# Low and high parts in the sums of a stick-breaking attention, with rounding and buffer order moved around it

**Trace summary.** The page is one execution under the profiler, slowest core; times in us unless marked ns, Lnnn a source line. Parts: engine busy times, 40 slices in busy tenths (PEclk is TensorE's granted clock), DMA queues, the critical chain, the costliest instruction groups (busy, mean ns, idle before and its releaser), DMA issues.

```text
span 4004.2 us, 52979 instructions
## 1 busy us (share of the span) xinstructions
PE 3863.3 (96%) x21476; PEld 2937.7 (73%) x21476; DVE 2646.1 (66%) x3278; ACT 1914.6 (48%) x2722; POOL 581.4 (15%) x656
## 2 busy tenths in 40 slices
PE   7999999999999999999999889999999999999999
PEld 5776567787776567787753467888888888888887
DVE  3336876577236876534245572989889848898898
ACT  4326765423326765423336543544545645445454
POOL 0001111101002111201028851000001430000010
PEclk9999999999999999999999999999999989999999
DMA  4110100143111100022100011112112101111111
GB/s 171 61 45 24 23 1 1 64 182 113 54 52 36 23 1 1 22 108 71 55 32 1 4 43 57 59 53 74 43 53 74 43 32 53 64 53 43 68 59 64
DMA packets 56147, 208.31 MB, mean 52 GB/s; under 512 B 14560, under 2 KB 15200, under 8 KB 43872
## 3 DMA queue, kind: packets, MB, share of 16 engines
q1 hardware_dynamic: 41648, 150.25, 10.8%
q10 hardware_dynamic: 14256, 54.67, 3.8%
HBM read 188.12 MB, written 12.58 MB: 50 GB/s over the span
## 4 chain that ended last, share of the span: by engine, by line
PE 83%; DVE 9%; ACT 3%; issue 3%; POOL 1%; DMA 1%; SPq 0%; ACTq 0%; DVEq 0%; POOLq 0%
PE ps L1590 30%; PE ps L932 15%; PE ps L1299 3%; PE ps L1154 3%; PE ps L1156 3%; PE ps L1155 3%; PE ps L1022 2%; PE ps L1255 2%; PE ps L1352 2%; PE ps L1240 2%; PE ps L1341 1%; PE ps L1039 1%; PE ps L1270 1%; PE ps L988 1%; PE ps L1395 1%
## 5 line engine op out<-in xcount | busy, mean ns | idle before, releaser
L1590 PE MATMUL ps<-x_piece0hi,w_piece0hi 128*128 128x512 f32 x672 | 263.1, 391 | 0.0
L1590 PE MATMUL ps<-x_piece1hi,w_piece1hi 128*128 128x512 f32 x672 | 262.3, 390 | 0.2 <-DVE x_piece1lo L3219 0.2
L1590 PE MATMUL ps<-x_piece0lo,w_piece0hi 128*128 128x512 f32 x672 | 262.2, 390 | 0.0
L1590 PE MATMUL ps<-x_piece0hi,w_piece0lo 128*128 128x512 f32 x672 | 262.0, 390 | 0.0
L1590 PE MATMUL ps<-x_piece1lo,w_piece1hi 128*128 128x512 f32 x672 | 261.4, 389 | 0.0
L1590 PE MATMUL ps<-x_piece2hi,w_piece2lo 128*128 128x512 f32 x672 | 261.4, 389 | 0.0
L1590 PE MATMUL ps<-x_piece1hi,w_piece1lo 128*128 128x512 f32 x672 | 261.4, 389 | 0.0
L1590 PE MATMUL ps<-x_piece2hi,w_piece2hi 128*128 128x512 f32 x672 | 261.4, 389 | 0.0
L1590 PE MATMUL ps<-x_piece2lo,w_piece2hi 128*128 128x512 f32 x672 | 261.4, 389 | 0.0
L932 PE MATMUL ps<-n_hi_m,w_lo 128*128 128x512 f32 x608 | 239.3, 394 | 0.0
L2638 DVE TENSOR_REDUCE small<-ps 128x1 f32<-128x1024 f32 x128 | 154.7, 1214 | 29.5 <-PE ps L1299 29.4
(11 more groups left out here) (457 smaller groups left out, 10407.3 us busy)
## 6 DMA issues: line engine op xcount, KB each, us to landing
w<-in_wstream SPq DMA_DIRECT2D x87, 1024.0 KB, 4.9
arena<-in_wstream SPq DMA_DIRECT2D x40, 1024.0 KB, 4.9
arena<-in_wstream ACTq DMA_DIRECT2D x16, 1024.0 KB, 5.5
out<-h ACTq DMA_DIRECT2D x32, 256.0 KB, 2.2
h<-in_na_bias ACTq DMA_DIRECT2D x6, 1152.0 KB, 5.2
h<-in_xT SPq DMA_DIRECT2D x2, 2048.0 KB, 12.2
m<-in_wstream SPq DMA_DIRECT2D x4, 1024.0 KB, 16.1
h<-in_xT ACTq DMA_DIRECT2D x4, 1024.0 KB, 12.0
```

The source lines that it names most:

```text
L1590: last = mm(dst[:, e, :], a_part[:, pair, k, f], b_part[:, k, :], start=(n in FRESH and half == 0 and k == 0 and t == 0), stop=(half == 1 ...
```

**Old kernel.**

| what | value |
|---|---|
| measured time, median of 3 | 4013.03 us (4010.7 to 4014.51) |
| the profiled execution's own time | 4006.06 us |
| its span | 4004.2 us, 52979 instructions |
| PE busy | 3863.3 us (96%) |
| DVE busy | 2646.1 us (66%) |
| ACT busy | 1914.6 us (48%) |
| POOL busy | 581.4 us (15%) |
| chain that ended last | PE 83%, DVE 9%, ACT 3%, issue 3% |

**Task.**

```python
def one_block(args):                       # stick-breaking attention
    z = jnp.einsum('bhqd,bhkd->bhqk', qb, kf) * scale
    causal = key_pos[None, :] < q_pos[:, None]
    log_beta = jax.nn.log_sigmoid(z)
    log_1m_beta = jnp.where(causal, jax.nn.log_sigmoid(-z), 0.0)
    tail = lax.cumsum(log_1m_beta, axis=3, reverse=True) - log_1m_beta
    w = jnp.where(causal, jnp.exp(log_beta + tail), 0.0)
    return jnp.einsum('bhqk,bhkd->bhqd', w.astype(v.dtype), v)

def pool_mixer(h, pool_w, pool_scale):     # h = h + pool_mixer(rms_norm_2(h, ln), ...)
    for g, window in enumerate(POOL_WINDOWS):
        xg = hf[..., g * POOL_GROUP:(g + 1) * POOL_GROUP]
        outs.append(causal_window_mean(xg, window) - xg)
    y = jnp.stack(outs, axis=2)
    y = jnp.einsum('blgc,gcd->blgd', y, pool_w.astype(jnp.float32))
    return (y.reshape(bsz, seqlen, D_MODEL) * pool_scale).astype(h.dtype)
```

**Change tried.** In the stick-breaking stage, ScalarE copies each softplus tile to a rounded high part, VectorE subtracts it to get the low part, and the triangle and the key sums multiply both parts. The triangle and the ones are rounded-float tiles, and the key sums of both heads go to one tile through a padded block of ones. The high parts lie in the weight buffers, so the loads from the block behind the first eight of the next stages wait for this stage. In the latent stage, the rounding of the gate block is done in halves over more steps, and two parts of the gate product come earlier. In the pooling layer the steps take another order, the squares of the second half of the tokens are taken between the steps, the windows have four banks instead of two, and VectorE's splitting of the next weights is spread out.

```diff
--- before.py
+++ after.py
...
@@ -412,7 +413,7 @@
 FIRST_ROOTED = [(k, hf) for hf in range(H2) for k in range(KT)]
...
 GATED = {(x.tile, x.hf): i + 1 for i, x in enumerate(END) if x.kind == "gate"}
-STEP_ORDER = (4, 5, 6, 7, 0, 1, 2, 3)
+STEP_ORDER = (6, 7, 4, 5, 0, 1, 2, 3)
 ADA_FIRST = 8
...
 ADA_ROW_AT = {at: i for i, at in enumerate((3, 5, 7, 9, 12, 14, 16, 18, 19, 20, 22, 23, 24, 26, 27, 29))}
@@ -453,6 +454,7 @@
 LAYER_STREAMED = LAYER1_BLOCKS - ADA_BLOCKS
...
                    for layer in range(L) for b in range(2)}
+BREAK_FREED_AT = L * LAYER_STREAMED + 8
 DIFFERENTIAL_AT = {LAYER_STREAMED * layer + LAYER_STREAMED - GATE_BLOCKS - OUT_BLOCKS: layer for layer in range(L)}
...
@@ -477,7 +479,8 @@
 LAT_GATE_ORDER = (0, 1, 2, 3, 6, 7, 8, 9, 10, 11, 4, 5, 12, 13, 14, 15)
...
 DF_SUM_BANK = (6, 7, 4, 5)
-LAT_ROUND_AT = LAT_STEPS - 2
+LAT_ROUND_AT = (LAT_STEPS - 4, LAT_STEPS - 3)
+LAT_REST_AT = (LAT_STEPS - 2, LAT_STEPS - 1)
 LAT_FACTORS_AT = {2 * NT + 2 + i: divmod(i, 2) for i in range(4)}
...
 NA_STEPS = len(NA_PAIRS)
@@ -667,11 +670,14 @@
         s5_half, at = region(arena, at, S5_G * S5_GH)
...
         sb_mask, at = region(arena, sb_end, 2, P)
-        sb_tri, at = region(arena, at, P)
+        sb_tri, at = rounded_at("sb_tri", "arena", ARENA, at, P), at + P
         s5_bb, at = region(arena, at, 2, S5_G * S5_GH)
...
         s5_turn, at = region(arena, at, 256)
+        sb_ones, at = rounded_at("sb_ones", "arena", ARENA, at, 192), at + 192
         assert at <= ARENA, at
+        sb_lo = rounded_at("sb_lo", "arena", ARENA, sb_at, 3, 2, HALF)
+        sb_hi = [rounded_at(f"sb_hi{i}", f"w{i // 2}", BLK, i % 2 * S, 2, HALF) for i in range(3)]
         s5_c, _ = region(rope_cos, 0, 2, S5_G * S5_GH)
...
@@ -812,6 +818,8 @@
                     sp.wait_ge(sems["acc_ready"], 8 * (j - 1))
...
                     sp.wait_ge(sems["lat_rs"], LATENT_FREED_AT[j])
+                if j == BREAK_FREED_AT:
+                    sp.wait_ge(sems["av_done"], SB_U)
                 sp.dma_start(w[j % 2][:, :], a["wstream"][STREAMED[j]]).then_inc(sems[f"w_loaded{j % 2}"], 16)
...
             def differential_loads(layer):
@@ -1110,6 +1118,11 @@
                         pe.wait_ge(sems["lat_rstd"], LAT_C * layer + LAT_AHEAD)
...
                             differential_sums(layer, i)
+                    if s == LAT_STEPS:
+                        end_blocks[0] = split_block(BW)
+                        pe.wait_ge(sems["lay_split"], E * layer + 16)
+                        pe.wait_ge(sems["lat_m_done"], 2 * (LAT_PAIRS * layer + LAT_PAIRS - 1))
+                        end_part(layer, range(GATE_SPLIT))
                     if 1 <= s <= LAT_STEPS:
...
                             pe.wait_ge(sems["lat_d_act"], 10 * layer + 6)
@@ -1121,10 +1134,7 @@
                             pe.wait_ge(sems["lat_m_done"], 2 * (LAT_PAIRS * layer + hp) + hf)
...
                     if s == LAT_STEPS + 1:
-                        end_blocks[0] = split_block(BW)
-                        pe.wait_ge(sems["lay_split"], E * layer + 16)
-                        pe.wait_ge(sems["lat_m_done"], 2 * (LAT_PAIRS * layer + LAT_PAIRS - 1))
-                        end_part(layer, range(GATE_SPLIT))
+                        end_part(layer, range(GATE_SPLIT, 2 * GATE_SPLIT))
                     if s >= 2:
...
                     if 1 <= s <= LAT_STEPS:
@@ -1135,7 +1145,7 @@
                         if s >= 1:
...
                         latent_sums(layer, LAT_AT[s], 6, LAT_W)
-                end_part(layer, range(GATE_SPLIT, KT))
+                end_part(layer, range(2 * GATE_SPLIT, KT))
                 pe.wait_ge(sems["pt_act"], T.since("pt_act", LAT_STEPS))
...
                 for hf in range(H2):
@@ -1390,17 +1400,20 @@
                 def tails(u):
...
                     width = (hf + 1) * HALF - q0
-                    pe.wait_ge(sems["sp_done"], T.since("sp_done", u + 1))
+                    pe.wait_ge(*on("sp_lo", u + 1))
+                    parts = (sb_hi[u % 3], sb_lo[:, u % 3, :, :])
                     for j in range(2):
-                        last = mm(ps[:, 2 * (u % 3) + j, 0:width], sb_tri, sb_l[:, u % 3, j, 0:width],
-                                  start=False, stop=True, skip_group_check=True)
+                        for x in parts:
+                            last = mm(ps[:, 2 * (u % 3) + j, 0:width], sb_tri[:, :], x[:, j, 0:width],
+                                      start=False, stop=True, skip_group_check=True)
                     last.then_inc(sems["tri_done"], 1)
...
                             pe.wait_ge(sems["e_done"], T.since("e_done", SB_LATER[u]))
-                        for j in range(2):
-                            last = mm(ps[64 * j:64 * j + 64, 7, 0:width], ones[:, 0:64], sb_l[:, u % 3, j, 0:width],
-                                      start=True, stop=True, skip_group_check=True)
+                        for part, x in enumerate(parts):
+                            for j in range(2):
+                                last = mm(ps[:, 7, 0:width], sb_ones[:, 64 - 64 * j:192 - 64 * j], x[:, j, 0:width],
+                                          start=(part == 0 and j == 0), stop=(part == 1 and j == 1))
                         last.then_inc(sems["tail_done"], 1)
...
                 def values_of(u):
@@ -1647,12 +1660,12 @@
...
                 f, hf = BAND_ORDER[g]
-                if g >= 2:
-                    pe.wait_ge(sems["band_free"], g - 1)
+                if g >= 4:
+                    pe.wait_ge(sems["band_free"], g - 3)
                 z = [m[:, t, f * P:f * P + P] for t in range(NT)]
...
                     t = 4 * hf + s
-                    dst = ps[:, 4 + g % 2, s * P:s * P + P]
+                    dst = ps[:, 4 + g % 4, s * P:s * P + P]
                     last = mm(dst, z[t], band0[:, f // 2, :] if t == 0 else band[:, f // 2, 0:P], start=True, stop=True,
...
                     if t:
@@ -1705,6 +1718,16 @@
                 slot[0] = 1 - s
...
                 nc.scalar.activation(home[s][:, :], w[s][:, :], ACT.Copy).then_inc(sems["w_hi"], 1)
+
+            def round_part(part):
+                s = slot[0]
+                cols = slice(part * BLK // 2, (part + 1) * BLK // 2)
+                if part == 0:
+                    act.wait_ge(sems[f"w_loaded{s}"], T.next(f"w_loaded{s}", 16))
+                last = nc.scalar.activation(w_hi[s][:, cols], w[s][:, cols], ACT.Copy)
+                if part:
+                    last.then_inc(sems["w_hi"], 1)
+                    slot[0] = 1 - s
...
                 return x[:, tile, hf * HALF:hf * HALF + HALF]
@@ -1937,8 +1960,8 @@
                         latent_pt(layer, 2 * s - 1)
...
                         gate_input(layer, u)
-                    if s == LAT_ROUND_AT:
-                        round_block()
+                    if s in LAT_ROUND_AT:
+                        round_part(LAT_ROUND_AT.index(s))
...
             act.dma_start(mats[:, :, :], a["mats"]).then_inc(sems["mats_in"], 16)
...
@@ -2143,7 +2166,14 @@
                     act.wait_ge(sems["a_link"], T.next("a_link"))
...
+                def softplus_high(u):
+                    hp, hf, kt, q0, _ = SB_UNITS[u]
+                    width = (hf + 1) * HALF - q0
+                    act.wait_ge(sems["sp_done"], T.since("sp_done", u + 1))
+                    nc.scalar.activation(sb_hi[u % 3][:, :, 0:width], sb_l[:, u % 3, :, 0:width], ACT.Copy).then_inc(sems["sp_hi"], 1)
+
                 softplus_log(0)
+                softplus_high(0)
                 for u in range(SB_U):
...
                     width = (hf + 1) * HALF - q0
@@ -2161,6 +2191,8 @@
                             act.wait_ge(sems["scaled_done"], T.since("scaled_done", e - 1))
...
                             .then_inc(sems["e_done"], 1)
+                    if u + 1 < SB_U:
+                        softplus_high(u + 1)
             phase_end()
...
             nc.scalar.preload_act_table_set("sigmoid_and_others")
@@ -2416,23 +2448,40 @@
                 q, k = g // 2, g % 2
...
                 nc.scalar.activation(x, x, ACT.Copy, scale=g2[:, T_ODD + g:T_ODD + g + 1]).then_inc(sems["odd_scaled"], 1)
-            for j in range(8):
+            nc.scalar.preload_act_table_set("natural_log_exp_and_others")
+
+            def odd_squares(j):
+
                 act.wait_ge(sems["h_final"], j + 1)
...
                     squared_tile(N_ODD, 2 * j + e, ring)
-            nc.scalar.preload_act_table_set("natural_log_exp_and_others")
-            for i, t in enumerate(STEP_ORDER):
-                if i % 4 == 0:
-                    hf = t // 4
-                    x = odd_rstd[:, 4 * hf:4 * hf + 4]
-                    act.wait_ge(sems["t_ss"], 2 * N_ODD + 2 - hf)
-                    nc.scalar.activation(x, ps[:, 6 + hf, 0:4], ACT.Ln, bias=EPS, scale=1.0 / D).then_inc(sems["a_link"], 1)
-                    act.wait_ge(sems["a_link"], T.next("a_link"))
```

(69 more changed lines are left out.)

**Effect.** The kernel now needs 1.5% more time.

The changed kernel takes 4069.06 us, median of 4 (4065.42 to 4080.74), against 4011.86 us before in the same session; the ratio is 1.0147, with a 95% interval of 1.0126 to 1.0169. It is slower by 57 us. The prediction said slower, by 23 us, in a range that ended at 4062 us.

A forecast was written before the change was run, and what follows sets the result against it. The prediction took the stick-breaking stage as close to TensorE-bound before, then set by a serial chain per unit. Sum: 4013 + 44 (chain) - 13 (pooling) - 5 (latent) = 4039 us; it said 4036, range 3995 to 4062 us.

The forecast's parts named there:

- The chain: Stick-breaking stage: sums through subtraction to triangle and signals, 6.1 us per full unit; 44 us more in all.
- The subtraction: Stick-breaking stage: added VectorE work per unit, near 1.1 us, taken from the profile row of the maximum.
- The saving on the products: Stick-breaking stage: split triangle products about 1.1 us less per full unit, key sums unchanged; up to 35 us off TensorE.
- The gains elsewhere: Pooling layer: steps not awaiting all squares, four banks, 13 us off; two latent stages: split rounding, 5 us off.
- The way to the other side: Additions and clamps overlap better, triangle saving shows half, pooling regains clock: about 3985 us; faster by over 0.2%: 0.22.

**Why the prediction had the sign right and the size wrong.**

The prediction said 4036 us, slower by 23 us, in a range of 3995 to 4062 us. Measured were 4069.1 us, against 4011.9 before.

**The cause.** The split of the softplus values put a copy on ScalarE and a subtraction on VectorE in front of each unit's triangle product, and VectorE's order put the subtraction behind work that itself waits for the unit before. That made the stick-breaking stage one serial chain per unit. The stage went from 221.9 to 310.7 us, and TensorE waited 91.6 us in it for the subtraction, where it had waited 12.8 us for the maximum. The 89 us of the stage are the whole loss; the other parts of the change gave 32 us back. With the old stage put back alone the kernel took 3980.4 us against 4069.1; with the split products kept but the parts no longer made for each unit it took 3964.4 us. With the same instructions in another order (the addition of values behind the subtraction, the scores of two units ahead before the triangle) it took 3992.7 us, and the stage 238.2. So 72.5 of the 88.8 us are neither the products nor the amount of work, but what waits for what, with the lowered clock that came of it. The other 16 us stay open; in that run the subtraction waited 39.3 us for the copy, and the clock was 0.93.

**The chain was read rightly.** The prediction followed a full unit through sums, scores, clamp, addition, subtraction and triangle, at 6.1 us, and priced the stage at 44 us more: 64 us for the twelve units of a head pair, where they measured 77.7. The chain is there in the timeline, step by step. The forecast of a slower kernel came out right by its own mechanism and not by luck.

**What failed: the chain was priced with durations from a stage at full clock.** The prediction took TensorE's products at the lengths they had before, with TensorE busy 94% and the granted clock at 0.99. The chain that it forecast leaves TensorE waiting, and in the changed kernel TensorE is busy 70% and the clock is 0.85 on the average, between its levels of 1.2 and 2.4 GHz. The same 512-column scores take 776 ns on the average instead of 644, and they lie on the chain. One filler product per unit in the wait, whose result nobody uses, brought the clock to 0.98 and the kernel from 4069.1 to 4033.8 us; all scores of the stage then took 46.3 us of busy time instead of 57.5. That is 35 us, more than half of the 45 by which the stage outgrew its price, and the stage with the filler (275.2 us) is 53 us longer than the old one, not far from the 44 forecast. The Trainium skill, "TensorE: Matmul & The Clock Gate", section "HAM oscillation — how this bites in real kernels", describes a kernel whose short stretches of products each run at the low clock, because TensorE waits for a DMA between them. This trace agrees that such a rhythm lowers the clock, with waits for VectorE in the place of the DMA. But these are short, 1.9 us on the average, and here the clock goes up and down: from 2058 to 2250 us no wait for the subtraction was over 2.5 us, and still the clock was 0.64 in one 10 us row and 1.00 in others.

**The subtraction was priced too low.** The estimate was 1.1 us for a full unit, less than the row of the maximum (1.225 us), from which it was taken; it measured 1.30 us on the average and up to 1.67. With GpSimd's table work left out it was 1.22 us, and the kernel 13 us faster. Those 13 us are barely clear of the scatter. All subtractions together were only 4.5 us shorter there, and the additions waited 3.7 us less for GpSimd's scaling of the output; where the rest comes from is open. Where they overlap both are longer: a GpSimd operation of 0.61 us took 1.47 beside a subtraction of 1.67. The Trainium skill, "SBUF — State Buffer", section "SBUF: two separate sides", says that GpSimd and a VectorE operation with two SBUF inputs hold a shared pair of ports for a whole instruction in turn; the stretched pair agrees with that, and so does the longest subtraction of 1.22 us once GpSimd was quiet.

**The chain does not always go through the clamp.** The forecast spells the chain out for a full unit and does not say what it does where neighbours differ in width. In the first eight units of a head pair full and narrower ones alternate, and where a narrow clamp stands beside a wide product of values, the addition waits for the values: in the turn from 2153.5 to 2161.3 us the clamp ended at 2158.6 us and the values at 2158.9. Moving the addition behind the subtraction gained 42 us where 20 to 35 were expected. A part of this is the clock, which rose from 0.85 to 0.91. The two parts were not told apart.

Clock (35) and GpSimd (13) account for about 48 us of the 89 if they add up, which leaves 41, near the 44 of the priced chain. That they add up was not tried, so the nearness may be chance.

**The saving on the products was put too high.** The forecast allowed TensorE up to 35 us less by the split products (its own 1.1 us for each of 36 widths would be 40). With the parts not made for each unit, the triangle took 49.3 us of busy time instead of 76.2, and the key sums 34.1 instead of 32.9, at a clock of 0.94 instead of 0.98. TensorE was busy 24 us less in the stage, and the stage was 14 us shorter.

**The gains elsewhere were priced too low.** The prediction took 18 us off for the pooling and latent parts; alone they gave 32 us. The pooling layer gave 18 where 13 was said: the windows that ran at 0.50 of the clock now run at 1.00, and the wait of 5.9 us between steps is gone. Which of its edits (the order of the steps, the squares between them, four banks instead of two) did how much was not tested. The stages ahead of the stick-breaking one gave 9 us, not 5, by the rounding in halves and the earlier parts of the gate product; which of the two did it was not tested. This error lies the other way from that of the stage and hides about a quarter of it: the sum came to 4039 us (4036 was said, without a row for the 3 us), the stage alone would have moved it up by 45 and the other parts down by 11 to 14.

**The way to the other side did not come.** Of its three conditions one came, the pooling layer's clock. It also asked that additions and clamps overlap better than chained. In the order that the change has they cannot; in the reordered kernel they do, and that kernel is 19 us faster than before. Even so its stage (238.2 us) is 16 us longer than the old one, so this split pays nothing in any form that was run with its parts made: the whole gain of that kernel is that of the other parts.

**What to carry to other kernels.**

When work is added in front of a product, draw the order of each engine over two or three units and look for a loop that closes within one unit: its length, and not the busy time, set the stage time here. If that loop lets TensorE wait in each turn, price its products at a lowered clock as well. The cheapest remedy here was order: bring forward what does not depend on the unit at hand, and put back what nobody waits for.

**What the runs showed of the hardware that was not expected.**

45 extra plain 512-column products, placed where TensorE waited about 2 us per unit, made the kernel 35 us faster: the granted clock went from 0.85 to 0.98 over the same stretch, while TensorE's busy time in 160 us went from 112.4 to 135.5. Apart from the fillers its products took 175 us in the stage instead of 216. The clock had fallen although no wait for the subtraction between 2058 and 2250 us was over 2.5 us.

A subtraction of 1024 columns with both inputs in SBUF took 1.22 us at most with GpSimd's table work left out, and up to 1.67 beside it, while the maximum and the clamp of the same width, which read PSUM, stayed at 1.22 us on the average in both runs.

A rounded product of 512 columns followed the one before it after 0.24 us at full clock (2161.62, 2161.86 and 2162.10 us in the changed kernel), where a plain triangle product took two instructions of 0.51 us of busy time each. The key sums gained nothing by it: plain, on half the columns of the array, they took 32.9 us of busy time, in split form 34.1.
